# Final LayerNorm of a transformer layer: ScalarE's row sums and GpSimd's means run two tiles ahead

## The edit

ScalarE computes `total` of tiles 0 and 1 first, and `total` of tile t+2 ahead of `square` of tile t. GpSimd computes `nm` of tiles 0 and 1 first, and `nm` of tile t+2 ahead of `vf` and `rf` of tile t. The scratch that ScalarE's full-width results go to has five slots in place of four, and lies elsewhere in the same buffer. The instructions and their number stay the same.

```diff
-        junk = big[:, 0:4 * D].rearrange("p (s n) -> p s n", s=4)
+        junk = big[:, 8 * D:13 * D].rearrange("p (s n) -> p s n", s=5)
...
-            for t in range(NT):
+            def minus_mean(t):
                 pool.wait_ge(S["f_sum"], t + 1)
                 pool.tensor_scalar(nm[:, t:t + 1], sums[:, t:t + 1], -1.0 / D, None, ALU.mult).then_inc(S["f_nm"], 1)
+
+            minus_mean(0)
+            minus_mean(1)
+            for t in range(NT):
+                if t + 2 < NT:
+                    minus_mean(t + 2)
                 pool.wait_ge(S["f_sq"], t + 1)
...
             def total(t):
                 act.wait_ge(f_in[t], 16)
-                act.activation(junk[:, t % 2, :], fin[:, t, :], ACT.Identity, accum_out=sums[:, t:t + 1]).then_inc(S["f_sum"], 1)
+                act.activation(junk[:, t % 3, :], fin[:, t, :], ACT.Identity, accum_out=sums[:, t:t + 1]).then_inc(S["f_sum"], 1)
...
-                act.activation(junk[:, 2 + t % 2, :], fin[:, t, :], ACT.Square, bias=nm[:, t:t + 1], accum_out=sq[:, t:t + 1])\
+                act.activation(junk[:, 3 + t % 2, :], fin[:, t, :], ACT.Square, bias=nm[:, t:t + 1], accum_out=sq[:, t:t + 1])\
                    .then_inc(S["f_sq"], 1)
 
             total(0)
+            total(1)
             for t in range(NT):
-                if t + 1 < NT:
-                    total(t + 1)
+                if t + 2 < NT:
+                    total(t + 2)
                 square(t)
```

## The computation

```python
ffn = hier_moe(x, w_router_group[l], b_router_group[l], w_router_expert[l],
               b_router_expert[l], w1[l], w3[l], w2[l])
x = layer_norm(ALPHA * x + ffn, ln_ffn_g[l], ln_ffn_b[l])

def layer_norm(x, g, b):
    mu = jnp.mean(xf, axis=-1, keepdims=True)
    var = jnp.mean(jnp.square(xf - mu), axis=-1, keepdims=True)
    y = (xf - mu) * lax.rsqrt(var + LN_EPS) * g.astype(jnp.float32) + b.astype(jnp.float32)
```

## Baseline

| | before |
|---|---|
| time, median of 3 | 1997.7 us (1993.77 to 2000.5) |
| profiled execution, time / span | 1996.24 us / 1994.5 us |
| ScalarE's first `total` in the last stage | at 1933.96 us |
| VectorE's second pass, first and last start | 1939.5 us and 1989.4 us |
| DMA engines busy, 1946 to 1951 us | 1.03 of the stretch, 410 GB/s |
| DMA engines busy, 1964 to 1985 us | 0.38 of the stretch, 154 GB/s |
| VectorE busy, 1964 to 1985 us | 16.43 of 21.00 us |
| ScalarE busy, 1964 to 1985 us | 13.77 of 21.00 us |
| GpSimd busy, 1964 to 1985 us | 12.20 of 21.00 us |

### Its profile

One profiled execution on the slowest core, in us unless ns is written; L12 is line 12 of the kernel. 1 busy time (PEld: TensorE's weight loads), 2 busy tenths in 40 slices (PEclk: granted clock), 3 DMA queues, 4 the chain that ended last, 5 costly groups with the idle time before them and its releaser, 6 DMA issues.

```text
span 1994.5 us, 23761 instructions
## 1 busy us (share of the span) xinstructions
PE 1669.9 (84%) x7569; PEld 1291.2 (65%) x7570; DVE 1313.2 (66%) x1781; ACT 786.0 (39%) x1367; POOL 348.0 (17%) x333
## 2 busy tenths in 40 slices
PE   1793689787997899798729999999999999999940
PEld 0682478455864578454427888888888887788830
DVE  3599559852987658742377947564665598574947
ACT  2311430233022420221117735553554577463735
POOL 3102200220011200000022212222212121121225
PEclk9995689887998889898868999999999999999975
DMA  6882144123431241025327967996696999687965
GB/s 191 265 278 84 38 163 158 43 95 115 172 127 37 90 172 60 1 84 201 130 81 262 368 203 232 305 303 182 200 314 183 307 377 372 212 284 263 362 204 235
DMA packets 145874, 386.55 MB, mean 194 GB/s; under 512 B 17486, under 2 KB 27887, under 8 KB 138638
## 3 DMA queue, kind: packets, MB, share of 16 engines
q1 hardware_dynamic: 131662, 334.31, 46.2%
q0 software_dynamic: 14144, 51.39, 10.8%
HBM read 312.27 MB, written 73.40 MB: 193 GB/s over the span
## 4 chain that ended last, share of the span: by engine, by line
PE 64%; issue 12%; DVE 9%; DMA 7%; ACT 4%; POOL 3%; SPq 1%; POOLq 0%; DVEq 0%; ACTq 0%
PE bank L695 11%; PE bank L763 8%; PE bank L926 8%; PE bank L928 8%; PE bank L927 8%; DMA arena<-in_w_dram 5%; PE bank L941 4%; PE bank L943 4%; PE bank L942 3%; DVE big L1286 2%; PE bank L778 2%; PE bank L907 2%; PE bank L717 1%; ACT bank L989 1%; DVE rest L1557 1%
## 5 line engine op out<-in xcount | busy, mean ns | idle before, releaser
L1557 DVE TENSOR_TENSOR rest<-arena,high 128x1024 fp32r<-128x1024 f32 x256 | 300.4, 1220 | 57.1 <-ACT high L1128 56.5
L1286 DVE SCALAR_TENSOR_TENSOR big<-big,cols 128x512 f32<-128x512 f32 x480 | 329.6, 747 | 3.4
L926 PE MATMUL bank<-high,xeh 128*128 128x512 f32 x768 | 305.8, 398 | 13.3 <-DVE xel L1549 13.3
L928 PE MATMUL bank<-high,xel 128*128 128x512 f32 x768 | 301.2, 392 | 0.0
L927 PE MATMUL bank<-rest,xeh 128*128 128x512 f32 x768 | 300.8, 392 | 0.0
L1128 ACT CAST high<-arena 128x1024 fp32r<-128x1024 f32 x256 | 253.5, 1051 | 78.8 <-DVE big L1536 37.8
L695 PE MATMUL bank<-xTh,ring 128*128 128x512 f32 x832 | 262.5, 396 | 12.0 <-issue 7.3
L763 PE MATMUL bank<-arena,big 128*128 128x512 f32 x512 | 232.8, 610 | 4.6 <-issue 4.6
L695 PEld LDWEIGHTS bank<-xTh,ring 128*128 128x128 f32 x832 | 159.8, 192 | 47.2 <-issue 9.0
L763 PEld LDWEIGHTS bank<-arena,big 128*128 128x128 f32 x512 | 99.0, 197 | 126.2 <-issue 126.2
L926 PEld LDWEIGHTS bank<-high,xeh 128*128 128x128 f32 x768 | 145.2, 189 | 44.3 <-issue 15.5
(11 more groups left out here) (208 smaller groups left out, 2350.5 us busy)
## 6 DMA issues: line engine op xcount, KB each, us to landing
arena<-in_w_dram SPq DMA_DIRECT2D x96, 2048.0 KB, 14.8
ring<-wi_d SPq DMA_DIRECT2D x42, 1024.0 KB, 4.8
wi_d<-ring SPq DMA_DIRECT2D x14, 1024.0 KB, 6.4
big<-in_x_dram SPq DMA_DIRECT2D x16, 512.0 KB, 4.2
res_d<-big SPq DMA_DIRECT2D x16, 512.0 KB, 3.6
arena<-res_d SPq DMA_DIRECT2D x16, 512.0 KB, 4.3
x_d<-arena SPq DMA_DIRECT2D x16, 512.0 KB, 2.6
sum_d<-arena SPq DMA_DIRECT2D x16, 512.0 KB, 3.6
```

The source lines that it names most:

```text
L926: pe.matmul(dst[:, :], xeh[:, k, :], wh13[s][w][:, k, :], start=(k == 0), stop=False)
L928: m = pe.matmul(dst[:, :], xel[:, k, :], wh13[s][w][:, k, :], start=False, stop=(k == KD - 1))
L1286: m = dve.scalar_tensor_tensor(acc[:, ct, :], u[:, ct, k:k + T], w, acc[:, ct, :], ALU.mult, ALU.add)
L1557: dve.tensor_tensor(wl[s][w][:, k2, :], we[s][w][:, k2, :], f32(wh13[s][w][:, k2, :]), ALU.subtract)\
```

## On the chip

The edit hardly moved the run time (-0.21%).

The changed kernel takes 1993.19 us (median of 10 runs, 1989.96 to 1996.81), the kernel before in the same comparison 1997.3 us (10 runs, 1993.77 to 2002.54). The ratio is 0.9979, with a 95% interval of 0.9969 to 0.9989: about 4.2 us less, a small gain that is clear of the noise and lies within the 0.3% either way to which the forecast gave its largest chance. The profiled execution has a span of 1988.8 us.

The account below looks back on a forecast made before the run. The prediction took VectorE's two passes as the tile's bound, with GpSimd held behind them, at 3.1 us a tile. 2.6 us lost in the opening and 3.4 us won gave about 1 us less: 1996.5 us, range 1991 to 2001 us.

Parts of the forecast that it names:

- the opening: Start of the last stage: the first square waits for tile 2's sums, so the first second pass comes 2.6 us later.
- the likeliest class: Whole kernel: a time within 0.3% of the kernel before, given a chance of 0.79.
- the 3.4 us allowed: Tiles of the last stage: a gain of 15 times 0.23 us from taking the mean out of the loop.
- The hold of GpSimd behind VectorE: Last stage: one VectorE pass holds the variance, the next the power, and the second pass waits; 3.24 us a tile.
- the time of a tile: Last stage after the change: estimated 3.1 us, between 2.85 us where GpSimd slips in and 3.24 us where not.
- the gap of 0.12 us: VectorE in the last stage: about 0.12 us taken for each of two gaps in a tile.
- The floor of VectorE: Last stage: VectorE's passes of 1.31 and 1.28 us and two gaps, 2.83 us a tile; alone, 7.5 us won.
- the next paragraph: The prediction's passage on the last stage saying GpSimd's small instructions are held while VectorE works; estimate 3.1 us a tile.
- The strongest way to the other side: Last stage: mean, variance and power each held behind a pass, 3.6 us a tile, about 2004 us.

## Afterwards

### Why the prediction was right or wrong

**The main cause.** Before, each tile of the last LayerNorm waited for a loop through ScalarE's square, GpSimd's variance and power, and GpSimd's mean of the next tile: 3.33 us. Forming the mean ahead of the variance and power took the wait for the power out of ScalarE's way, and the tile fell to 2.95 us, which gives 5.7 us over 15 tiles. The squares are then done ahead, so the first pass of a tile starts 1.20 us after the second pass of the tile before and not 1.40 us, and the variance is held by that second pass and no longer in some tiles (five of fifteen, 3.49 us each in place of 3.24 us) by the first. Two runs show that GpSimd's order does this. With its old order put back and ScalarE's sums still two tiles ahead, the tile was 3.34 us again and the kernel took 1.0018 times the time of before (0.9998 to 1.0037). With GpSimd's mean one tile ahead and ScalarE's order as before, the tile was 2.98 us and the kernel took 0.9960 times the time of before (0.9943 to 0.9977). In the changed kernel the opening lost 1.5 us of the 5.7 us, and 4.2 us stay.

**The direction and the size of the whole.** The forecast was 1996.5 us and about 1 us of gain, inside 0.3% in either direction; measured were 1993.19 us and 4.2 us. Direction, range and the likeliest class held. The gain itself was put at a quarter of what came: the tiles gave 2.3 us more than the 3.4 us allowed, and the opening took 1.1 us less than the 2.6 us allowed. Time within 0.3% would have come with no gain at all, so that class says nothing for the mechanism; the two terms below do.

**The hold of GpSimd behind VectorE was the right mechanism.** The prediction said that the variance would be held by one pass and the power by the next, and that the second pass would wait for the power. The trace after shows just this: the variance grows from a median of 0.192 to 1.162 us and ends 0.05 us after a second pass, the power ends 0.42 us after the next first pass, and VectorE waits 0.53 us for it. With VectorE's passes at half width and nothing changed on GpSimd, the power took 0.880 us in place of 1.489 us, and a held variance 0.76 us, where a held one in the kernel before took 1.29 us. The Trainium skill, page SBUF — State Buffer, section Who interferes with whom, says that a VectorE instruction with two inputs in SBUF contends with a GpSimd instruction that reads SBUF. The trace agrees as to VectorE's two passes, which both read the tile and a row of constants.

**The term that was mis-sized: the time of a tile.** The prediction took 3.1 us, between 2.85 us where GpSimd's instructions run beside VectorE's passes without being held and 3.24 us where they are held. In the steady tiles both were held, and yet the tile is 3.01 us, lower than the figure for that case. The step that failed is the gap of 0.12 us taken after every pass of VectorE. The 3.24 us come out as 1.28 us of second pass, 0.12 us of gap, 1.31 us of first pass, 0.42 us of power behind it and 0.11 us to the next second pass. Before, that gap was a wait for the square. ScalarE's square starts when the mean is there, beside the second pass, and its last part ends at 1950.86 us; the first pass starts at 1950.89 us, 1.40 us after the second pass:

```profile
1949.49 1.28 DVE L1629 SCALAR_TENSOR_TENSOR arena<-arena,rf 128x1024 f32<-128x1024 f32 x1 [0.53 <-POOL rf L667]
1949.62 1.15 ACT L1197 ACTIVATE big<-arena,nm 128x1024 f32<-128x1024 f32 x1 [0.96 <-POOL nm L662]
1950.67 0.19 ACT L1197 ACTIVATION_READ_ACCUMULATOR big<-arena,nm 128x1 f32 x1
```

In the changed kernel the square is done long before: that of the eighth tile ends at 1953.62 us and its first pass starts at 1959.48 us, 1.20 us after the second pass of the seventh tile. This takes 0.20 us out of a held tile, and the first pass at 1.28 in place of 1.31 us takes 0.03 us: 3.24 less 0.23 is 3.01. The last two intervals, without means, then lower the average to 2.95 us. The saving is 0.38 us a tile and not 0.23 us: 5.7 us in place of 3.4 us.

**The floor of VectorE was too high for the same reason.** It was given as 2.83 us a tile and measured as 2.52 us, in the last tiles of the changed kernel and in all tiles of a kernel without the variance instruction. "What bounds the tile afterwards is VectorE" was wrong as it stood, though the next paragraph took it back: GpSimd held behind VectorE bounds the steady tile of 3.01 us. Without the variance the kernel took 0.9945 of the time of before.

**The opening.** The prediction said 2.6 us lost, because the first square now stands behind the sum of tile 2; measured were 1.50 us. The direction held. The 2.6 us came from one landing of tile 2's data, whose sum started 7.17 us after the first load was issued. In the trace after, that sum starts 6.08 us after it, 1.1 us sooner, which is the difference between 2.6 and 1.5 us. The landing differs from one execution to the next: with two tiles of lead and the old GpSimd order it was 6.64 us, and the opening lost 2.0 us. So the 1.50 us belongs to one execution, and that the stage's 4.23 us comes so near the difference of the medians is in part chance. With one tile of lead in place of two, nothing was lost (5.50 us against 5.53 us before) and the steady tile stayed at 3.01 us.

**The strongest way to the other side**, the mean held too at 3.6 us a tile, did not come: the mean took a median of 0.219 us, because it starts right when the power ends, 0.13 us before VectorE's second pass. That it can be held is real: in a kernel that leaves out the variance instruction its median was 0.878 us.

### What to carry to other kernels

When a loop runs through several engines, ask which instruction of the next round stands behind the last one of this round only by the order of issue, and move it ahead by as little as breaks the loop: one tile gave here the same steady tile of 3.01 us as two, without the later start. While VectorE was busy with two-input passes, a small GpSimd instruction cost by its place and not by its own length: a variance of 0.19 us when free cost 0.49 us in each steady tile. Put as few of them as possible between two passes. Take the pace of an engine from a stretch in which it waits for nothing; gaps read beside a wait belong to the wait.

### What the runs showed of the hardware

- Two passes of VectorE that do not depend on each other start 1.20 us apart at a length of 1.28 us; where the later one waits for the earlier on the same tile it is 1.31 us (1980.56 to 1981.87 us in the trace after). In the first case the records overlap by 0.08 us.
- The power ends 0.40 to 0.45 us after the pass that holds it, at both widths (0.42 us at 1024 columns, 0.43 us at 512), and it does not hold the next pass in that time. In the kernel without the variance, where VectorE does not wait for it, a power ended at 1940.83 us, 0.52 us into a pass that still took 1.28 us.
- A GpSimd instruction that starts together with a pass is not always held. In the kernel before, the variance started 0.04 or 0.05 us after the first pass in fifteen tiles. In five of them it was held and took 1.29 us; in ten it took 0.19 us, and then the pass took 1.31 in place of 1.28 us. In the kernel without the variance a power of 0.56 us began 0.01 us after a second pass, and neither was lengthened:

```profile
1944.14 1.28 DVE L1633 SCALAR_TENSOR_TENSOR arena<-arena,rf 128x1024 f32<-128x1024 f32 x1
1944.15 0.56 POOL L670 TENSOR_TENSOR rf<-sq,mhalf 128x1 f32<-128x1 f32 x1
```

The Trainium skill, page SBUF — State Buffer, section SBUF: two separate sides, says that whichever of the two starts first has the shared ports for its whole instruction and the other fully blocks. The trace agrees where the pass started first by 0.09 us or more: there every GpSimd instruction of the last stage, in all six traces, ended after the pass. It does not agree in the row above, where the two ran side by side, nor for the 0.19 us variances that started 0.05 us into a pass. What decides between a held and a free start within some hundredths of a microsecond stays open.
